# Keeping the last two prompt tiles' activations in SBUF between the up and the down projection

### What is the reference?

```python
x = x + mixer_output(pool_out, h, o, head_gain, w_out, x.dtype)   # mixer: pooling and mLSTM heads
a = jnp.square(jax.nn.relu(jnp.einsum('btd,df->btf', rmsnorm(x, norm2), w_up)))   # 1024 -> 4096
x = x + jnp.einsum('btf,fd->btd', a, w_down)                                      # 4096 -> 1024
y = rmsnorm(x, norm_f)
```

### What does the change do?

Tiles 14 and 15 are the last pair of the first pass (g = 7). Their activations are written by VectorE into `aTp`, two tiles' worth of SBUF (16 KB a partition) laid over mixer buffers, and not into `ast`, and they are not stored to `aTd`; their residual stays in `xt3` and `xt0` and is not stored to `x2d`. The second pass takes these two tiles first (order 14, 15, 0 to 7, SP, 8 to 13 in place of 0 to 7, SP, 8 to 15). `aTp` is also two of the three load buffers `aTl` of the second pass. The first reloads (n = 2, 3) are issued after `upend`.

```diff
-            DMA(pr, 'sp', x2d[128 * i:128 * i + n, :], x_[r_, :], [xk], ['x2d%d' % i], 'x2s%d' % xs_, 512e3)
+            if i not in (14, 15):
+                DMA(pr, 'sp', x2d[128 * i:128 * i + n, :], x_[r_, :], [xk], ['x2d%d' % i], 'x2s%d' % xs_, 512e3)
...
+        xdn = pbt("xdn", [128, 4, D], BF16)
+        NA = 3
+        aTp = pbt("aTp", [128, 2, 32, 128], BF16)
+        del pl.span["aTp"]
+        aTl = [aTp[:, 0], aTp[:, 1], pbt("aTl2", [128, 32, 128], BF16)[:]]
+        for t in range(2):
+            lo = t_off["aTp"][0] + 8192 * t
+            pl.place("aTl%d" % t, lo, lo + 8192)
+            for h in range(2):
+                pl.place("aTl%dh%d" % (t, h), lo + 4096 * h, lo + 4096 * h + 4096)
...
-                a = ast[uc[0] % 2]; ak = 'ast%d' % (uc[0] % 2); uc[0] += 1
+                if g < 7:
+                    a = ast[uc[0] % 2]; aks = ['ast%d' % (uc[0] % 2)]; uc[0] += 1
+                    av4 = a[:].rearrange("p t f c -> p f t c")
+                else:
+                    aks = ['aTl%dh%d' % (t, fo // 2) for t in range(2)]
+                    av4 = aTp[:, :, 8 * fo:8 * fo + 8, :].rearrange("p t f c -> p f t c")
...
-                    V(pr - UPV, vtt(av, rv, rv, ALU.mult), ['rr%d' % r_], [ak], cV(512))
-                DMA(pr - 300, 'sp', aTd[2 * g:2 * g + 2, :, 8 * fo:8 * fo + 8, :].rearrange("t p f c -> p t f c"), a[:], [ak],
-                    ['aTd%d' % g], 'S' + ak, 512e3)
+                    V(pr - UPV, vtt(av, rv, rv, ALU.mult), ['rr%d' % r_], aks, cV(512))
+                if g < 7:
+                    DMA(pr - 300, 'sp', aTd[2 * g:2 * g + 2, :, 8 * fo:8 * fo + 8, :].rearrange("t p f c -> p t f c"), a[:], aks,
+                        ['aTd%d' % g], 'S' + aks[0], 512e3)
...
-        xb = xt
+        xi = lambda n: 3 if n == 0 else 0 if n == 1 else (2, 1, 0)[(n - 2) % 3]
...
-        order = list(range(8)) + [SP] + list(range(8, 16))
+        order = [14, 15] + list(range(8)) + [SP] + list(range(8, 14))
 
         def loads(n):
+            if n < 2:
+                return
...
-            DMA(pr - 190, 'sp', xb[n % 3][0:nr, :], x2d[128 * t:128 * t + nr, :], ['x2d%d' % t], ['xt%d' % (n % 3)], 'x%d' % (n % 3), 512e3)
+            DMA(pr - 190, 'sp', xt[xi(n)][0:nr, :], x2d[128 * t:128 * t + nr, :], ['x2d%d' % t] + (['upend'] if n < 4 else []), ['xt%d' % xi(n)], 'x%d' % xi(n), 512e3)
...
-                      [ak] + (['upend'] if q else []) + ['wdn%d' % u for u in range(4 * q, 4 * q + 4)], [bk(b)] + (['dn%d' % n] if half and q else []), 16 * mm_cost(512))
+                      [aq[q]] + (['upend'] if q else []) + ['wdn%d' % u for u in range(4 * q, 4 * q + 4)], [bk(b)] + (['dn%d' % n] if half and q else []), 16 * mm_cost(512))
```

More of the change, by code:

```diff
@@ L1046, in build, with pbt @@
                 pl.place('xn2T%d%d' % (gs, half), *pl.span['xn2T%d' % gs])
+        pb = [((mix_base + 63) // 64) * 64]
+        def pbt(name, shape, dt=F32):
+            n = 1
+            for s in shape[1:]:
+                n *= s
+            size = n * (4 if dt == F32 else 2)
+            off = pb[0]
+            pb[0] = off + ((size + 31) // 32) * 32
+            assert pb[0] <= top, name
+            return sb(name, shape, dt, at=off)
+        xdn = pbt("xdn", [128, 4, D], BF16)
[8 more added lines that the diff above has]
+                pl.place("aTl%dh%d" % (t, h), lo + 4096 * h, lo + 4096 * h + 4096)
         uc = [0]
@@ L1063, in up @@
                         P(pr, fns, ['xn2T%d0' % gs, 'xn2T%d1' % gs, 'wup%d0' % fo, 'wup%d1' % fo], [bk(b)] + (['upend'] if g == 7 and fo == 3 and fp == 3 else []), 8 * mm_cost(256))
-                    av = a[:].rearrange("p t f c -> p f t c")[:, 2 * fp:2 * fp + 2, :, :]
+                    av = av4[:, 2 * fp:2 * fp + 2, :, :]
                     r_ = rc[0] % 2; rc[0] += 1
@@ L1119, in build @@
         DMA(2000, 'sp', pool_s[:, 0:11, :], spool[:, 4:15, :], ['nk8'], ['o_pool_s'], 'pool_s', 360e3)
[L1122 to L1132, removed]
         wdn = []
         w_dn_v = w_down.rearrange("(f p) d -> p f d", p=128)
-        xdn = pbt("xdn", [128, 4, D], BF16)
         homes = [t_off[x][0] for x in ('wu', 'wq', 'wk', 'wv', 'wo')] + [t_off['w_out_sb'][0], t_off['w_out_sb'][0] + 8192]
@@ L1145, in build @@
             DMA(1650 + u, 'pool', t[:], w_dn_v[:, 4 * u:4 * u + 4, :], (['wdn%d' % (u - 2)] if u > 1 else []) + (['dtlast'] if u > 2 else []), ['wdn%d' % u], 'Lwdn%d' % u, 2048e3)
-        NA = 3
-        aTl = [pbt("aTl%d" % i, [128, 32, 128], BF16) for i in range(NA)]
         gfB = pbt("gfB", [128, D])
         junk = pbt("junk", [128, D], BF16)
-        xb = xt
+        xi = lambda n: 3 if n == 0 else 0 if n == 1 else (2, 1, 0)[(n - 2) % 3]
         NC = 3
@@ L1179, in loads @@
             if t == SP:
-                av = aTl[a][:].rearrange("p f c -> p (f c)")[:, 0:2048].rearrange("p (f c) -> p f c", c=64)
+                av = aTl[a].rearrange("p f c -> p (f c)")[:, 0:2048].rearrange("p (f c) -> p f c", c=64)
                 DMA(pr - 200, 'sp', av, aTs[:, :, :], ['aTs'], ['aTl%d' % a], 'LaTl%d' % a, 512e3)
             else:
-                DMA(pr - 200, 'sp', aTl[a][:], aTd[t], ['aTd%d' % (t // 2)] + (['upend'] if n == 2 else []), ['aTl%d' % a], 'LaTl%d' % a, 1024e3)
+                DMA(pr - 200, 'sp', aTl[a], aTd[t], ['aTd%d' % (t // 2)] + (['upend'] if n == 2 else []), ['aTl%d' % a], 'LaTl%d' % a, 1024e3)
             nr = 64 if t == SP else 128
-            DMA(pr - 190, 'sp', xb[n % 3][0:nr, :], x2d[128 * t:128 * t + nr, :], ['x2d%d' % t], ['xt%d' % (n % 3)], 'x%d' % (n % 3), 512e3)
+            DMA(pr - 190, 'sp', xt[xi(n)][0:nr, :], x2d[128 * t:128 * t + nr, :], ['x2d%d' % t] + (['upend'] if n < 4 else []), ['xt%d' % xi(n)], 'x%d' % xi(n), 512e3)
         def down(n):
@@ L1190, in down @@
             a = aTl[n % NA]; ak = 'aTl%d' % (n % NA)
-            x_ = xb[n % 3]; xk = 'xt%d' % (n % 3)
+            x_ = xt[xi(n)]; xk = 'xt%d' % xi(n)
+            aq = ['aTl%dh%d' % (n, q) if n < 2 else ak for q in range(2)]
             nr = 64 if t == SP else 128
@@ L1194, in down @@
             if t == SP:
-                av = a[:].rearrange("p f c -> p (f c)")[:, 0:2048].rearrange("p (f c) -> p f c", c=64)
+                av = a.rearrange("p f c -> p (f c)")[:, 0:2048].rearrange("p (f c) -> p f c", c=64)
             else:
-                av = a[:]
+                av = a
             last = n == 16
@@ L1234, in down @@
             if t == SP:
-                DMA(pr, 'act', ys[:, :], x_[r_, :], [xk], ['o_ys'], 'x2s%d' % (n % 3), 256e3)
+                DMA(pr, 'act', ys[:, :], x_[r_, :], [xk], ['o_ys'], 'x2s%d' % xi(n), 256e3)
             else:
-                DMA(pr, 'act', yp[128 * t:128 * t + 128, :], x_[:], [xk], ['o_yp%d' % t], 'x2s%d' % (n % 3), 512e3)
+                DMA(pr, 'act', yp[128 * t:128 * t + 128, :], x_[:], [xk], ['o_yp%d' % t], 'x2s%d' % xi(n), 512e3)
         for n in range(3):
```

### What did one profiled run look like?

One profiled execution on the slowest core, in us unless ns is written; L12 is line 12 of the kernel. 1 busy time (PEld: TensorE's weight loads), 2 busy tenths in 40 slices (PEclk: granted clock), 3 DMA queues, 4 the chain that ended last, 5 costly groups with the idle time before them and its releaser, 6 DMA issues.

```text
span 789.8 us, 16975 instructions; the slowest of 8 cores (780.7 to 789.8 us)
## 1 busy us (share of the span) xinstructions
PE 753.6 (95%) x6811; PEld 529.5 (67%) x6865; DVE 440.9 (56%) x955; ACT 361.1 (46%) x872; POOL 157.9 (20%) x243
## 2 busy tenths in 40 slices
PE   5879999999999999999999999899999999999996
PEld 4666777868787887778788878668644446444442
DVE  3565886867788777877587677332323243511212
ACT  4454777658676776775475565322110011101002
POOL 7524331432222022212032321000011121000000
PEclk8879999999999999999999999899999999999999
DMA  8999995535333342443312689893656546553411
GB/s 147 183 195 176 193 195 132 126 90 122 93 110 106 107 141 62 99 107 97 116 55 81 120 172 206 184 232 118 211 184 260 198 156 258 200 186 125 178 47 53
DMA packets 53813, 114.91 MB, mean 145 GB/s; under 512 B 21383, under 2 KB 24823, under 8 KB 49750
## 3 DMA queue, kind: packets, MB, share of 16 engines
q1 hardware_dynamic: 21150, 63.31, 24.6%
q0 software_dynamic: 9648, 29.20, 22.7%
q10 hardware_dynamic: 22936, 21.31, 8.4%
HBM read 96.41 MB, written 39.64 MB: 172 GB/s over the span
## 4 chain that ended last, share of the span: by engine, by line
PE 76%; DVE 9%; DMA 6%; ACT 4%; issue 3%; POOL 1%; ACTq 0%; SPq 0%; DVEq 0%; POOLq 0%
PE B L429 74%; DMA aTd<-ast 3%; DMA wo<-w_in 2%; PE B L432 1%; DVE zt L441 1%; DVE ast L438 1%; DVE mixh L441 1%; ACT xn L426 1%; DVE Cf L441 1%; ACT Dt L426 1%; DMA xn2T<-xn 1%; ACT rr L426 1%; DVE qs L438 1%; DMA C0b<-sC 1%; DVE xt L438 0%
## 5 line engine op out<-in xcount | busy, mean ns | idle before, releaser
L429 PE MATMUL B<-xn2T,wup 128*128 128x256 bf16 (+1 forms) x2304 | 249.8, 265 | 4.6 <-DVE xt L438 2.9
L429 PEld LDWEIGHTS B<-xn2T,wup 128*128 128x128 bf16 x2304 | 204.7, 98 | 30.0 <-DVE xt L438 3.2
L429 PE MATMUL B<-wdn,aTl 128*128 128x512 bf16 x876 | 197.1, 379 | 1.3 <-issue 0.3
L429 PEld LDWEIGHTS B<-wdn,aTl 128*128 128x128 bf16 x896 | 87.0, 98 | 104.2
L438 DVE TENSOR_TENSOR ast<-rr 128x512 bf16<-128x512 f32 x132 | 95.8, 726 | 77.6 <-ACT rr L426 49.2
L438 DVE TENSOR_TENSOR xt<-xt,B 128x512 f32<-128x512 f32 (+1 forms) x68 | 46.5, 684 | 156.4 <-PE B L429 154.6
L426 ACT ACTIVATE rr<-B 128x512 f32<-128x512 f32 x132 | 78.2, 593 | 100.5 <-PE B L429 76.4
L426 ACT ACTIVATE junk<-xt 128x1024 bf16<-128x1024 f32 (+2 forms) x18 | 18.2, 1009 | 191.3 <-DVE xt L438 191.3
L429 PE MATMUL B<-w_out_sb,mixT 128*128 128x512 bf16 (+1 forms) x257 | 59.1, 379 | 0.8
L452 POOL TENSOR_TENSOR kz<-ktm,wsm 64x512 bf16<-64x512 bf16 x16 | 17.0, 1076 | 156.1 <-PE B L429 145.9
L426 ACT ACTIVATE xn<-xt 128x1024 bf16<-128x1024 f32 (+2 forms) x34 | 35.7, 1051 | 26.9 <-DVE xt L438 18.8
(11 more groups left out here) (214 smaller groups left out, 969.9 us busy)
## 6 DMA issues: line engine op xcount, KB each, us to landing
aTd<-ast SPq DMA_DIRECT2D x32, 512.0 KB, 4.1
aTl<-aTd SPq DMA_DIRECT2D x16, 1024.0 KB, 6.0
wup<-w_up POOLq DMA_DIRECT2D x8, 1024.0 KB, 35.6
x2d<-xt SPq DMA_DIRECT2D x16, 512.0 KB, 3.2
xt<-x2d SPq DMA_DIRECT2D x16, 512.0 KB, 4.7
yp<-xt ACTq DMA_DIRECT2D x15, 512.0 KB, 3.4
wdn<-w_down POOLq DMA_DIRECT2D x7, 1024.0 KB, 15.3
xt<-xp SPq DMA_DIRECT2D x12, 512.0 KB, 4.3
```

The source lines that it names most:

```text
L429: return lambda: nc.tensor.matmul(out, lhsT=lhsT, rhs=rhs, start=start, stop=stop)
```

### How long did it take before?

| | before |
|---|---|
| time, median of 3 runs | 794.0 us (793.75 to 797.44) |
| the profiled execution: its time, its span | 790.87 us, 789.8 us |
| spans of cores 0 to 7 | 789.8, 782.3, 782.0, 785.0, 788.3, 780.7, 781.8, 786.1 us |
| granted TensorE clock of cores 0 to 7 | 0.979, 0.986, 0.987, 0.979, 0.985, 0.985, 0.983, 0.980 |
| TensorE busy (slowest core) | 753.6 us, 95% |
| weight load, VectorE, ScalarE, GpSimd busy | 529.5, 440.9, 361.1, 157.9 us |
| DMA, mean over the span | 145 GB/s, 114.91 MB |

### What happened to the run time?

New time over old: 0.9943, so faster.

The changed kernel takes 788.28 us against 793.78 us (medians of 20 executions each). Three executions of the changed kernel and four of the kernel before were in a slower state (over 810 us) and are left out of the ratio, which is 0.9943, 95% interval 0.9921 to 0.9965: faster by 0.57%. The profiled execution took 788.66 us.

The account below looks back on a forecast made before the run. The slowest core bounds the kernel: with cores 0 and 4 at about 784 and 785 us, core 7 sets the end, 789.8 to 786.1, a gain of 3.7 us. From 794.0 that gives 790.3 us, 8 times in 10 between 786.5 and 794.5.

Parts of the forecast that it names:

- The price of the stall on core 0: At the up-to-down hand-over: 2.79 and 0.94 us of TensorE time lost, 1.1 and 1.3 us for lower clock, some 6 us.
- Nothing else is gained in the second pass: Down projection: the work is the same and its loads keep their distance of three tiles, so no gain there.
- Most of it is not seen: At the end of the kernel: core 7, at 786.1 us, sets the end, so 3.7 us of some 6 us shows.
- The rival way to end slower: Last up group waits for small stores reading mixer buffers: TensorE stands some 8 us, about 800 us; chance of slower 0.12.
- the change takes exactly these buffers out of the last group: At the hand-over: the last up group no longer uses the two staging buffers whose stores took 12.61 and 14.78 us.
- the last weights alone: At the hand-over: 3 MB of stores and 3 MB of reloads dropped, so the last down projection weights come sooner; unpriced.

### Why was the prediction right, and which step of it was not?

The forecast was 790.3 us, a gain of 3.7 us or 0.5%, with a range of 786.5 to 794.5 us; measured were 788.28 us, ratio 0.9943 (0.9921 to 0.9965). The main cause of the gain: around the hand-over from the up to the down projection, 512 KB stores of activations took 12 to 15 us to land on the two slowest cores, VectorE stood in order at the refill of the staging buffers, and TensorE stopped behind it. After the change VectorE waits for such a store on no core (4.6 to 20.5 us a core before), and from 488 to 526 us TensorE is busy for all of the 38 us at a granted clock of 1.00 on the two cores, 0 and 4, that had lost 3.8 and 5.7 us of busy time there. From the first store of the pair of tiles before the last (group 6) to the end, these two cores took 311.9 and 311.7 us before and 305.6 and 305.8 us after; the six others took 304.6 to 305.4 us before and 304.9 to 306.1 us after.

Right, point by point:

- **The price of the stall on core 0**, some 6 us with the lower clock: from that store to the end it took 6.3 us less, and core 4 5.9 us less. The span of core 0 fell from 789.8 to 784.9 us, where about 784 was forecast; core 4's fell from 788.3 to 784.7 us, where about 785 was.
- **Nothing else is gained in the second pass.** The six cores without a stall show no shorter time from that store to the end.
- **Most of it is not seen.** The forecast let core 7 set the end at 786.1 us. The size was close and the core was not, so that part was luck: core 7 came in at 783.1 us and core 3 at 787.6 us, up from 785.0. With the stall gone, what holds the end is the core that lost most at its start, and that is not the same core each time. Core 3 issued the store named above at 482.70 us, core 0 at 479.35 us. Windows of the changed kernel, 50 to 100 us, core 0 and then core 3:

```profile
50.00:100.00 50.00, 46.96 (x511) 35.24 (x511) 33.66 (x84) 28.49 (x76) 17.44 (x23) 0.94 1.02 181
...
50.00:100.00 50.00, 47.29 (x485) 36.52 (x486) 29.98 (x77) 29.45 (x76) 13.79 (x19) 0.85 1.02 179
```

  Core 3 has a granted clock of 0.85 there, against 0.94 on core 0, and 26 fewer matmuls in the records, long before anything that the change touches.
- **The rival way to end slower**, the kept tiles waiting for small stores that still read the mixer buffers under them: it did not come. On core 0 VectorE's writes into the kept buffer begin at 509.54 us and wait for nothing but ScalarE's results, at most 1.4 us.

The step that failed is the one that made the kept buffers the remedy, "the change takes exactly these buffers out of the last group". That is so of the code, but it does not account for the gap that came first. On core 0 2.79 of the 3.73 us of idle TensorE time, and the fall of the granted clock to 0.65 and 0.78 after it, came from a refill by group 6, which uses the staging buffers as before; on core 4 it was 2.7 of 5.7 us. With a third staging buffer for the last group and all traffic left in place, the gap in group 6 stayed, 1.6 us on two cores, and the ratio was 0.9978 (0.9945 to 1.0011). With the last group kept in SBUF but the early residual read, the 1 MB reload and the residual stores put back, it came again on two cores, 1.4 and 0.6 us. With the first reloads of the kernel before merely held back, it was gone on all eight. So what removed it is the traffic that the change drops or delays: a 512 KB residual read at 450 us that slowed the weight loads beside it (from the issue of one load to that of the third after it 26.3 to 27.3 us on average in the kernels with the read, 24.5 to 25.1 us in those without, none held), and a 1 MB reload and the residual stores ahead of group 6's second store. That each of the three is needed is not shown: without a held weight load the read alone was missing in one trace and the reload alone in one, the residual stores alone in none, and where the gap shows at all it shows on two or three cores of eight. The forecast counted the 6 MB less (6.29 measured) but credited them to the last weights alone, which did come sooner (15.2 us to land instead of 22.2).

The later gap, in the last group (0.94 us on core 0, 2.93 us on core 4), is the one that the forecast's step is about. Keeping the tiles in SBUF took VectorE's waits for staging buffers out of the last group, and no such gap came with it, whatever the traffic; nor did it with the third buffer. With the reloads held back, refills by the last group still cost three cores 0.6 to 0.8 us. But it was also absent where no residual reload waited in the store queue and the last group used the two buffers as before, and that kernel gained nothing (0.9996, 0.9967 to 1.0025). Where it stood, on cores 0 and 4 before the change, it followed the first gap. The four stores of a group wait for each other, because they write one key, so the late second store of group 6 passed its delay to the third, which left 0.07 us after it had landed and took 14.78 and 13.92 us itself. No run gave the stores keys of their own, so what that alone would bring is open.

How the 0.57% splits between the two stays open. With all of that traffic back the kernel kept 0.36% (ratio 0.9964, 0.9931 to 0.9997), no less than with the reload and the residual stores alone back and no gap at all (0.9960, 0.9937 to 0.9983); with the reloads held back alone it gained 0.24% (0.9976, 0.9957 to 0.9996), having found a new wait for its first reload. These intervals overlap each other and that of the change. Nor is it shown why a weight load held late did not bring the gap back (0.3 us on one core of eight); that fewer loads were then under way at once is only argued. Within the kernels with the gap, its size follows the landing time of group 6's second store, at whose landing the wait ends: 0.2 us at 9.92 us, 0.6 at 10.36, 1.4 at 11.13, 1.6 at 11.33 and 11.36, 2.7 at 12.45, 2.9 at 12.61, 3.1 at 12.85, 3.8 at 13.52.

### What carries over to other kernels?

When an engine waits for a buffer's store, ask which instruction it is that waits, and whose buffer: here the first gap, 2.9 us on core 0, belonged to work that the change did not touch, and other transfers made its store late. Then ask what the next store in line waits for: here it was the landing of the late one, by a key that they share, and not the queue. Put the removed traffic back without the rest, and the rest without the traffic; and look for reloads for the next stage that are issued earlier than they are needed: with one 1 MB reload put back ahead of it, a 512 KB store took 4.6 to 8.5 us to land instead of 2.8 to 5.0. On eight cores, price a gain by the core that is slowest when the stall is gone, expect that core to change from one execution to the next, and measure the stall itself from a mark just ahead of it to the end, core by core.

### What did the runs show of the hardware that was not expected?

- **Transfers on another queue delay a store.** Group 6's second store of activations (512 KB, SyncE's queue) landed in 2.8 to 5.0 us on the eight cores of the changed kernel. With one weight load of GpSimd's queue held so that it ran beside the store, and nothing put back, it took 6.6 to 9.0 us; with a 1 MB reload put back ahead of it on its own queue 4.6 to 8.5 us. It took 12.61 us (core 0 of the kernel before) and 13.52 us (core 0 with no reload waiting in the store queue) where weight loads, a 1 MB reload and a residual store were all under way. The Trainium skill, DMA: Bandwidth & Descriptors, "Issuing engines are not separate DMA queues", says that DMAs of all issuing engines run on the same 16 DMA engines and interleave. The traces agree: the DMA share of core 0 was 0.92 to 1.03 from 488 to 502 and from 508 to 514 us in the kernel before.
- **A read can tell 50 us later.** With the 1 MB reload and the residual stores put back into the changed kernel, a 512 KB read at 450 us on top of them told: the time from the issue of one weight load to that of the third after it rose from 24.6 to 26.9 us on average, and two cores of eight had a TensorE gap near 503 us where none had one without the read. On the nine cores with such a gap, over all kernels, the weight load issued beside the read let its successor go after 13.4 to 16.6 us; in the changed kernel it did after 10.6 to 13.0 us. That the delay came down to the gap by this road is argued: cores without a gap reach 14.4 us.
- **Not every gap cost clock.** After 2.9 us of idle TensorE time on core 0 of the kernel before the granted clock was 0.65 and then 0.78; with no reload waiting in the store queue it was 0.93 and 0.78 on core 0 (3.8 us) and 0.72 and then 1.00 on core 2 (3.1 us). It stayed at 1.00 on core 4 of the kernel before, through a gap of 2.7 us and a later one of 2.9 us, and after the gaps of 0.6 to 1.6 us. Two cores with nearly the same idle time so paid a different price, and a gap's price has to be read from its own windows.
